# One-hot matrices for expert gates: wide tensor_tensor operations and a packing copy, or one tensor_scalar per token

**Profile.** One profiled execution on the slowest core, in us unless ns is written; L12 is line 12 of the kernel. 1 busy time (PEld: TensorE's weight loads), 2 busy tenths in 40 slices (PEclk: granted clock), 3 DMA queues, 4 the chain that ended last, 5 costly groups with the idle time before them and its releaser, 6 DMA issues.

```text
span 3305.4 us, 59990 instructions
## 1 busy us (share of the span) xinstructions
PE 2830.1 (86%) x22067; PEld 2587.6 (78%) x22067; DVE 1936.6 (59%) x3521; ACT 1125.3 (34%) x2050; POOL 282.4 (9%) x377
## 2 busy tenths in 40 slices
PE   6735565899999999997368999984799999999998
PEld 5525454799999999995257888871589999999998
DVE  2365554698889655542733444453169888965554
ACT  1222220244444444441122444430024444444443
POOL 0013210000111000000000111112000011100000
PEclk9968987999999999998567999996799999999999
DMA  4300001254444455553001111124335444445543
GB/s 149 108 18 9 28 9 54 103 180 157 143 141 144 163 178 184 178 198 141 0 1 32 57 57 57 57 69 126 105 110 183 155 141 142 146 160 179 183 178 140
DMA packets 112353, 376.81 MB, mean 114 GB/s; under 512 B 14570, under 2 KB 24043, under 8 KB 111795
## 3 DMA queue, kind: packets, MB, share of 16 engines
q1 hardware_dynamic: 88562, 321.58, 27.9%
q0 software_dynamic: 13248, 43.39, 4.3%
q10 hardware_dynamic: 10368, 9.44, 0.9%
HBM read 370.34 MB, written 4.01 MB: 113 GB/s over the span
## 4 chain that ended last, share of the span: by engine, by line
PE 69%; issue 14%; DVE 11%; ACT 3%; ACTq 1%; DMA 1%; DVEq 0%; SPq 0%; POOLq 0%; POOL 0%
PE ps L701 67%; DVE arena L1193 4%; DVE arena L1197 3%; ACT arena L1799 2%; PE ps L939 1%; DMA arena<-in_cache_n 1%; ACTq L521 1%; PE ps L726 1%; DVE arena L1554 1%; DVE arena L1563 1%; ACTq L522 0%; DVE arena L1207 0%; DVE ring_lo L1193 0%; DVE arena L1558 0%; PE ps L945 0%
## 5 line engine op out<-in xcount | busy, mean ns | idle before, releaser
L1193 DVE TENSOR_TENSOR ring_lo<-ring,w_hi 128x1024 fp32r<-128x1024 f32 x512 | 626.1, 1225 | 458.6 <-ACT w_hi L1799 452.9
L1799 ACT ACTIVATE arena<-ps 128x264 f32<-128x264 f32 (+18 forms) x1021 | 414.3, 424 | 1240.7 <-PE ps L701 1082.3
L701 PE MATMUL ps<-arena 64*64 64x64 f32 (+11 forms) x5164 | 550.4, 292 | 230.8 <-DVE arena L1193 88.8
L701 PEld LDWEIGHTS ps<-arena 64*64 64x64 f32 (+4 forms) x5164 | 436.4, 164 | 334.8 <-DVE arena L1193 92.1
L1799 ACT ACTIVATE w_hi<-ring 128x1024 fp32r<-128x1024 f32 x512 | 541.9, 1059 | 390.5 <-PE ps L701 390.1
L701 PE MATMUL ps<-x_hi,w_hi 128*128 128x264 f32 x2048 | 595.9, 291 | 15.5 <-DVE ring_lo L1193 15.5
L701 PE MATMUL ps<-h_hi,w_hi 128*128 128x264 f32 x2048 | 580.1, 283 | 6.8 <-DVE ring_lo L1193 6.8
L701 PE MATMUL ps<-x_lo,w_hi 128*128 128x264 f32 x2048 | 585.6, 286 | 0.0
L701 PE MATMUL ps<-x_hi,ring_lo 128*128 128x264 f32 x2048 | 584.4, 285 | 0.0
L701 PE MATMUL ps<-h_lo,w_hi 128*128 128x264 f32 x2048 | 582.3, 284 | 0.0
L701 PE MATMUL ps<-h_hi,ring_lo 128*128 128x264 f32 x2048 | 582.0, 284 | 0.0
(11 more groups left out here) (160 smaller groups left out, 2331.3 us busy)
## 6 DMA issues: line engine op xcount, KB each, us to landing
ring<-in_wstream SPq DMA_DIRECT2D x608, 512.0 KB, 3.2
arena<-in_cache_t POOLq DMA_DIRECT2D x128, 192.0 KB, 2.6
arena<-in_cache_n ACTq DMA_DIRECT2D x72, 128.0 KB, 2.6
arena<-in_cache_n POOLq DMA_DIRECT2D x56, 128.0 KB, 2.8
arena<-in_mla_w POOLq DMA_DIRECT2D x1, 3072.0 KB, 10.2
arena<-in_state POOLq DMA_DIRECT2D x4, 512.0 KB, 4.4
out_wkv_s<-arena POOLq DMA_DIRECT2D x4, 512.0 KB, 3.9
xbuf<-in_x_t SPq DMA_DIRECT2D x1, 1056.0 KB
```

Of the source, the lines that this page charges most:

```text
L701: return nc.tensor.matmul(out, lhsT, rhs, start=start, stop=stop, **kw)
L1193: return v.tensor_tensor(out, a, b, op)
L1799: return nc.scalar.activation(out, in_, func, **kw)
```

**Starting point.**

- Time, median of 3 runs: 3303.09 us (3301.14 to 3311.65)
- The profiled execution's own time: 3307.07 us
- Its span: 3305.4 us
- PE (matmul) busy: 2830.1 us, 86%
- PEld (weight load) busy: 2587.6 us, 78%
- DVE busy: 1936.6 us, 59%
- ACT busy: 1125.3 us, 34%
- POOL busy: 282.4 us, 9%
- Mean granted TensorE clock: 0.917 of full speed

**Computes.**

```python
def peer_ffn(x, w_q, sub_keys, u_tab, v_tab):       # per block of tokens
    q = (xb @ w_q).reshape(n, 8, 2, 128)
    s = jnp.einsum('thcd,cnd->thcn', q, sub_keys)    # 128 keys in each half
    s1, i1 = lax.top_k(s[:, :, 0], 16)
    s2, i2 = lax.top_k(s[:, :, 1], 16)
    cand_s = s1[..., :, None] + s2[..., None, :]
    cand_e = i1[..., :, None] * 128 + i2[..., None, :]
    top_s, top_pos = lax.top_k(cand_s, 16)           # 8 heads x 16 experts per token
    experts = jnp.take_along_axis(cand_e, top_pos, axis=-1)
    gate = jax.nn.softmax(top_s, axis=-1)
    act = jax.nn.gelu(jnp.einsum('thkd,td->thk', u_tab[experts], xb))
    return jnp.einsum('thk,thkd->td', gate * act, v_tab[experts])
```

**Patch.** The one-hots of a set are made token by token, each by one `tensor_scalar` over a packed f16 row of the numbers 0 to 127, compared with a per-partition f32 scalar; for the gate products a second scalar multiplies the result. Both operands of the gate matmuls lie with the 128 keys of a token together. GpSimd's copy is gone, the buffers of a set go from two to three, and the picks and gates are kept in f32 (the gate parts rounded to f16 on the way).

```diff
-OHS = 2
+OHS = 3
...
-        oh1 = [a[:, 0:OHT * P].rearrange("p (n u) -> p n u", u=OHT) for a in oh]
-        oh2 = [a[:, OHT * P:2 * OHT * P].rearrange("p (n u) -> p n u", u=OHT) for a in oh]
-        oh1c = [a[:, 2 * OHT * P:3 * OHT * P].rearrange("p (u n) -> p u n", u=OHT) for a in oh]
-        oh2g = [a[:, 3 * OHT * P:].rearrange("p (k n u) -> p k n u", k=2, u=OHT) for a in oh]
+        oh = [a.rearrange("p (u k n) -> p u k n", u=OHT, k=3) for a in oh]
...
-            def gate_rows(layer):
-                for i in range(NSETS):
-                    pool.wait_ge(oh1_made, NSETS * layer + i + 1)
-                    nc.gpsimd.tensor_copy(oh1c[i % OHS], oh1[i % OHS].rearrange("p n u -> p u n")).then_inc(oh1_ready, 1)
...
-                    pe.wait_ge(oh1_ready, s0 + i + 1)
-                    pe.wait_ge(oh2g_made, s0 + i + 1)
+                    pe.wait_ge(oh_made, s0 + i + 1)
                     for u in range(OHT):
                         for k in range(2):
-                            last = mm(ps[:, b, u * P:(u + 1) * P], oh1c[st][:, u, :], oh2g[st][:, k, :, u], k == 0, k == 1)
+                            last = mm(ps[:, b, u * P:(u + 1) * P], oh[st][:, u, 0, :], oh[st][:, u, 1 + k, :], k == 0, k == 1)
...
-                own(v.tensor_copy(idxh[:, 2, :], rest))
-                own(tt(rest, rest, idxh[:, 2, :], ALU.subtract))
-                own(v.tensor_copy(idxh[:, 3, :], rest))
+                own(v.tensor_copy(gate16, rest))
+                own(v.tensor_copy(pick[:, 2, :], gate16))
+                own(tt(rest, rest, pick[:, 2, :], ALU.subtract))
+                own(v.tensor_copy(gate16, rest))
+                own(v.tensor_copy(pick[:, 3, :], gate16))
 
                 def one_hots(i):
 
                     st = i % OHS
-                    these = lambda lo, n: idxh[:, lo:lo + n, i * OHT:(i + 1) * OHT]
                     if i >= OHS:
                         dve.wait_ge(oh_used, s0 + i - OHS + 1)
-                    tt(oh1[st], keys8, these(0, 1).broadcast_to([P, P, OHT]), ALU.is_equal).then_inc(oh1_made, 1)
-                    tt(oh2[st], keys8, these(1, 1).broadcast_to([P, P, OHT]), ALU.is_equal).then_inc(oh2_made, 1)
-                    dve.wait_ge(oh2_made, s0 + i + 1)
-                    tt(oh2g[st], oh2[st].unsqueeze(1).broadcast_to([P, 2, P, OHT]),
-                       these(2, 2).unsqueeze(2).broadcast_to([P, 2, P, OHT]), ALU.mult).then_inc(oh2g_made, 1)
+                    for u in range(OHT):
+                        of = lambda k: pick[:, k, i * OHT + u:i * OHT + u + 1]
+                        v.tensor_scalar(oh[st][:, u, 0, :], keys16, of(0), None, ALU.is_equal)
+                        for k in range(2):
+                            last = v.tensor_scalar(oh[st][:, u, 1 + k, :], keys16, of(1), of(2 + k),
+                                                   ALU.is_equal, ALU.mult)
+                    last.then_inc(oh_made, 1)
```

More of the change, by code:

```diff
@@ L175, in build @@
         OH_AT = W_AT + WHI * D
-        oh_words = OHT * 5 * P // 2
+        oh_words = OHT * 3 * P // 2
         KEY_AT = OH_AT + 2560
-        ARENA = KEY_AT + OHT * P // 2 + 5 * T // 2 + 2 * T
+        ARENA = KEY_AT + P // 2 + 4 * T + 2 * T
         XN_AT = HID - DC * T
@@ L308, in build @@
         oh = [arena[:, OH_AT + s * oh_words:OH_AT + (s + 1) * oh_words].bitcast(F16) for s in range(OHS)]
-        oh1 = [a[:, 0:OHT * P].rearrange("p (n u) -> p n u", u=OHT) for a in oh]
-        oh2 = [a[:, OHT * P:2 * OHT * P].rearrange("p (n u) -> p n u", u=OHT) for a in oh]
-        oh1c = [a[:, 2 * OHT * P:3 * OHT * P].rearrange("p (u n) -> p u n", u=OHT) for a in oh]
-        oh2g = [a[:, 3 * OHT * P:].rearrange("p (k n u) -> p k n u", k=2, u=OHT) for a in oh]
-        idx_at = KEY_AT + OHT * P // 2
-        keys8 = arena[:, KEY_AT:idx_at].bitcast(F16).rearrange("p (n u) -> p n u", u=OHT)
-        idxh = arena[:, idx_at:idx_at + 5 * T // 2].bitcast(F16).rearrange("p (k t) -> p k t", t=T)
+        oh = [a.rearrange("p (u k n) -> p u k n", u=OHT, k=3) for a in oh]
+        idx_at = KEY_AT + P // 2
+        keys16 = arena[:, KEY_AT:idx_at].bitcast(F16)
+        pick = arena[:, idx_at:idx_at + 4 * T].rearrange("p (k t) -> p k t", t=T)
         hpart = arena[:, ARENA - 2 * T:ARENA].rearrange("p (g t) -> p g t", g=2)
@@ L320, in build @@
         rest = A(T)
+        gate16 = A(T // 2).bitcast(F16)
         S = A(2 * 16 * P, 2, 16, P)
@@ L464, in build @@
         sel_ready = sem("sel_ready")
-        oh1_ready = sem("oh1_ready")
         oh_used = sem("oh_used")
-        oh1_made = sem("oh1_made")
-        oh2_made = sem("oh2_made")
-        oh2g_made = sem("oh2g_made")
+        oh_made = sem("oh_made")
         xhi_ready = sem("xhi_ready")
@@ L647, in _ @@
             pool.wait_ge(st_out, 64)
-            gate_rows(0)
             pool.wait_ge(x_added, 2)
@@ L673, in _ @@
                     page(pool, cache_n, it * NSLOT + n, cpN[n], natp_in[n])
-            gate_rows(1)
             pool.wait_ge(x_added, 4)
@@ L1344, in peer @@
                 tt(x_lo[:, :], xnbuf, x_hi[:, :].bitcast(F32), ALU.subtract).then_inc(xlo_ready, 1)
-                v.tensor_copy(keys8, C("iota").unsqueeze(2).broadcast_to([P, P, OHT]))
+                v.tensor_copy(keys16, C("iota"))
                 u0 = TILES[f"peer{layer}"]
@@ L1383, in peer @@
                     tell(bank_free[4 + i])
-                v.tensor_copy(idxh[:, 0:2, :], idx[:, 0:2, :])
+                v.tensor_copy(pick[:, 0:2, :], idx[:, 0:2, :])
                 own(v.tensor_scalar(rest, idx[:, 2, :], GATE_UNIT, None, ALU.mult))
-                own(v.tensor_copy(idxh[:, 2, :], rest))
-                own(tt(rest, rest, idxh[:, 2, :], ALU.subtract))
-                own(v.tensor_copy(idxh[:, 3, :], rest))
+                own(v.tensor_copy(gate16, rest))
[3 more added lines that the diff above has]
+                own(v.tensor_copy(pick[:, 3, :], gate16))
                 def one_hots(i):
                     st = i % OHS
-                    these = lambda lo, n: idxh[:, lo:lo + n, i * OHT:(i + 1) * OHT]
                     if i >= OHS:
                         dve.wait_ge(oh_used, s0 + i - OHS + 1)
-                    tt(oh1[st], keys8, these(0, 1).broadcast_to([P, P, OHT]), ALU.is_equal).then_inc(oh1_made, 1)
-                    tt(oh2[st], keys8, these(1, 1).broadcast_to([P, P, OHT]), ALU.is_equal).then_inc(oh2_made, 1)
-                    dve.wait_ge(oh2_made, s0 + i + 1)
-                    tt(oh2g[st], oh2[st].unsqueeze(1).broadcast_to([P, 2, P, OHT]),
-                       these(2, 2).unsqueeze(2).broadcast_to([P, 2, P, OHT]), ALU.mult).then_inc(oh2g_made, 1)
+                    for u in range(OHT):
[5 more added lines that the diff above has]
+                    last.then_inc(oh_made, 1)
                 def hidden_made(n):
```

**After the run.** The edit hardly moved the run time (+0.34%).

The changed kernel takes 3318.77 us (median of 10 runs, 3313.09 to 3324.74), against 3307.64 us for the kernel before (10 runs, 3301.14 to 3314.15). The ratio is 1.0034, with a 95% interval of 1.002 to 1.0047: about 11 us slower. The profiled execution of the changed kernel has a span of 3312.9 us.

The account below looks back on a forecast made before the run. VectorE was to pass its slack and set the gate stage's pace: 20 us more over two layers, about 4 us for a third set ahead, at most a few us off for faster matmuls, giving 3326 us, range 3298 to 3360.

Parts of the forecast that it names:

- VectorE's cost of a set: Gate stage: twelve operations of 128 elements cost VectorE 2.44 us per set against 1.81 us before, 0.63 us more.
- VectorE becomes the limit: Gate stage of both expert layers: 31 us more VectorE work over 49 sets exceeds its 23.5 us of slack.
- The size of the gate stage's loss: Gate stage: 7.4 us too much over 49 sets, 20 us for 66 sets in each of two layers.
- The third set made ahead: Ahead of the gate stage: a third set now stands there and costs about 4 us more.
- Slack of the early groups can't be carried: Gate stage: VectorE's slack in early groups can't be carried to the late ones, where slack is smallest; no separate size.
- TensorE's gain from packing: Gate stage: eight f16 matmuls may run faster without gaps, but VectorE then sets the pace; a few us off at most.
- GpSimd's copy gives nothing: GpSimd's copy is on no path that ends late, so its removal gives nothing.

**Why the prediction was right on the side and wrong on the main cause.**

The prediction said 3326 us, slower, because VectorE would become the limit of the gate stage, in which each layer makes 66 sets of gate matrices, four tokens in a set. The kernel is slower, by 11 us, but most of that has another cause.

**Main cause: the start of the weight ring, shown.** The change's new buffers made the arena longer and moved the weight ring behind it, the buffer that the streamed weights land in, from a start 32 bytes past a multiple of 64 to a multiple of 64. The kernel before with that move alone took 3315.35 us against 3308.03, ratio 1.0024 (1.0012 to 1.0036). The changed kernel with the ring put back took 3310.21 us, ratio 1.0012 (0.9999 to 1.0025). By these times about two thirds of the 0.34% is the address; the intervals overlap, but the stages agree. It acts most in the output stage, whose instructions are the same: 2459 matmuls in 300 us in place of 2481, some 6.6 us in all. With a start at a lower granted clock in one layer more, the stage grew by 8.3 us, where the gate stage cost 4.1 us. A move of 32 bytes alone gives 2459, a move of 768 bytes gives 2481. Why such a start is slower was not found. The prediction left this out altogether: it took from the diff only the operations, and not that a longer buffer moves what is allocated behind it. So it is luck, as far as its argument goes, that the time came out clearly slower and nearer to 3326 us: what it did argue was worth 2 us when the ring stayed in place, not clear of zero, where it had added up some 20.

**VectorE's cost of a set: right.** It was put at 4 x 0.16 + 8 x 0.225 = 2.44 us, from operations elsewhere in the trace with one and with two per-partition scalars, and it is 2.44 us. The Trainium skill, page "VectorE: DVE Perf Modes", section on the TRN2 errata, gives 58 cycles and the element count over the mode's factor at 0.96 GHz, and adds that a single operation was measured longer, with a fixed part of about 150 cycles. For 128 elements at four per cycle the first makes an estimate of 94 ns for each of the twelve, or 1.1 us, and the second one of 190 ns, or 2.3 us. The trace doesn't agree with the first and is near the second, with a step between the two kinds: 0.16 us with one scalar and 0.225 us with two. The measurement decides.

**VectorE becomes the limit: right.** It is busy for 210.00 of 210 us, and TensorE waits 25.4 us for the lower weight halves in the first layer, 3.4 us before. With four of the twelve operations left out, the time fell to 3257.93 us (one run).

**The size of the gate stage's loss: the step that failed.** VectorE's extra work over its idle time, its slack, was taken from a window of 49 sets (31 us against 23.5 us) and scaled to 66 sets and two layers, 20 us. Measured from VectorE's gate multiply of the first set to that of the last, the stage grew by 4.0 us per layer, 8 us in all, of which 3.9 us came back before the output stage. Over the whole stage before, VectorE had 34.8 us of slack, more than the 31.7 us that the scaling gives, since the early part of the stage has most: 9.6 us in 819 to 870 us and 4.8 us in 972 to 1023 us (window, length, busy us of PE, PEld, DVE):

```profile
819.00:1097.00 278.00, 278.00 (x2324) 274.51 (x2323) 243.18 (x408) 117.32 (x290) 49.78 (x64) 1.00 0.41 143
```

And the stage no longer makes as many sets: 64 of the 66 fell in it before, 63 after, since three are made ahead. 63 x 2.44 less 64 x 1.81 us is 37.9 us; less 34.8 us of slack it is 3.1 us, near the measured 4.0. The third set made ahead was charged some 4 us, and cost nothing that shows: the first gate multiply starts at 818.38 us, at 818.96 before.

**"Slack of the early groups can't be carried": wrong.** VectorE was busy without a gap in the early groups too (2.44 + 1.48 us, a cycle of 3.92 us from 818.38 to 822.30), and a group of six sets and seven tiles, 25.9 to 26.0 us before wherever it lay, took 24.9 us early and 28.0 us late. The gate multiplies that open the first two groups and the last two of the changed kernel:

```profile
818.38 0.36 DVE L1179 TENSOR_TENSOR arena<-ps,arena 128x204 f32<-128x204 f32 x1
...
843.27 0.40 DVE L1179 TENSOR_TENSOR arena<-ps,arena 128x232 f32<-128x232 f32 x1
...
1055.06 0.61 DVE L1179 TENSOR_TENSOR arena<-ps,arena 128x456 f32<-128x456 f32 x1
...
1083.10 0.66 DVE L1179 TENSOR_TENSOR arena<-ps,arena 128x484 f32<-128x484 f32 x1
```

So the early groups paid for part of the late ones. They could because TensorE had become faster: with gaps put back in the moving operand of the gate matmuls, so that a set took TensorE 0.84 us again, the first four groups took 26.0 to 26.2 us.

**TensorE's gain from packing, "a few us at most": right in size.** A set's matmuls went from 0.84 to 0.43 us, 0.41 us for each of 132 sets or 54 us of TensorE's time. With the gaps put back in the moving operand the kernel took 3324.31 us, and the gate stage 284.73 in place of 282.25 us: 5 us in two layers is what packing was worth while VectorE set the pace. Less VectorE work shows the rest of it: the 3257.93 us with four operations left out are 50 us under the kernel before.

**GpSimd's copy gives nothing:** not tried by itself. In the kernel before, with the copies, TensorE was busy all through the stage (278.00 of 278 us).

**What to carry to other kernels.**

When a diff changes the size of a buffer, list what is allocated behind it, and look at stages whose instructions did not change: if their rate moved, run the old kernel with the padding alone. A count of instructions in a window of a stage that is busy all through showed a difference of 0.9% in every profile, where single times scattered by as much as the effect. To make small operations cheaper, count starts: twelve operations with per-partition scalars on 1536 elements in all took VectorE 2.44 us, three wide ones on 2048 elements had taken 1.81 us.

**What the runs showed of the hardware.**

- A weight ring that starts at a multiple of 64 bytes made the stream of fp32r matmuls slower than one that starts 32 bytes past it: 122.0 against 120.9 ns, in five profiles with the first start and in three with the second. Of these two the start aligned to the larger power of two was the slower; starts at a multiple of 128 were not tried.
- An f16 moving operand read at a step of four elements (8 bytes) cost 0.84 us for eight matmuls of 128 columns, and 0.43 us packed. The Trainium skill, page "SBUF — State Buffer", section "Door 1: The DMA port swizzle", has reads at full rate when at least two accesses fall in a line of 16 bytes, and names 8 bf16 elements as how far a step is free. The runs here don't agree: a step of four f16 elements doubled the time.
- In a row of `tensor_scalar` operations on 128 packed f16 elements, the next start came 0.16 us after one with one per-partition scalar and 0.225 us after one with two; the second scalar and its multiply cost about 0.06 us.
